# Three reorderings around the experts and the attention of a two-layer backbone step

**Trace summary.** One profiled execution on the slowest core, in us unless ns is written; L12 is line 12 of the kernel. 1 busy time (PEld: TensorE's weight loads), 2 busy tenths in 40 slices (PEclk: granted clock), 3 DMA queues, 4 the chain that ended last, 5 costly groups with the idle time before them and its releaser, 6 DMA issues.

```text
span 1829.2 us, 30770 instructions
## 1 busy us (share of the span) xinstructions
PE 1659.2 (91%) x13341; PEld 769.2 (42%) x13341; DVE 600.4 (33%) x1159; ACT 364.5 (20%) x764; POOL 313.2 (17%) x403
## 2 busy tenths in 40 slices
PE   4999788499999999999899688894999999999997
PEld 1888465133333333332278466582233333333322
DVE  4387565211011011111386477555111210210102
ACT  3477732000000000000232266411000000000000
POOL 1134201100110110111031188201101101111110
PEclk9999889699999999999899799896999999999999
DMA  9411635999999999999520401326999999999993
GB/s 353 147 70 47 251 143 225 407 381 385 394 407 412 402 405 404 410 406 365 218 83 1 190 24 47 116 92 254 350 400 389 405 410 397 406 415 399 406 347 115
DMA packets 57933, 524.98 MB, mean 287 GB/s; under 512 B 12607, under 2 KB 12895, under 8 KB 25038
## 3 DMA queue, kind: packets, MB, share of 16 engines
q1 hardware_dynamic: 47808, 490.36, 66.2%
q0 software_dynamic: 8176, 27.08, 5.3%
q10 hardware_dynamic: 1822, 5.64, 0.8%
HBM read 500.50 MB, written 22.55 MB: 286 GB/s over the span
## 4 chain that ended last, share of the span: by engine, by line
PE 80%; DVE 9%; DMA 4%; ACT 4%; issue 2%; POOL 1%; SPq 0%; DVEq 0%; POOLq 0%; ACTq 0%
PE ps L970 36%; PE ps L974 18%; PE ps L889 4%; PE ps L1231 4%; DMA W<-x_hat,gi_c 2%; PE ps L899 2%; PE ps L1260 2%; DMA ring<-in_mod_w 1%; PE ps L1277 1%; PE ps L1293 1%; PE ps L793 1%; PE ps L997 1%; PE ps L1115 1%; PE ps L1137 1%; PE ps L1116 1%
## 5 line engine op out<-in xcount | busy, mean ns | idle before, releaser
L970 PE MATMUL ps<-ring,W 128*32 128x512 f32 x4608 | 554.3, 599 | 3.9 <-issue 2.6
L974 PE MATMUL ps<-ring,W 128*16 128x512 f32 x2304 | 302.0, 596 | 0.0
L970 PEld LDWEIGHTS ps<-ring,W 128*32 128x32 f32 x4608 | 146.4, 111 | 335.8 <-issue 333.7
L1316 ACT ACTIVATE W<-ps 128x512 f32<-128x512 f32 (+5 forms) x136 | 71.3, 541 | 890.0 <-PE ps L1012 707.7
L1846 DVE TENSOR_TENSOR W<-ps,amod 128x1024 f32<-128x1024 f32 (+1 forms) x32 | 28.5, 891 | 487.0 <-PE ps L997 365.2
L970 PE MATMUL ps<-over_rows,W 128*32 128x512 f32 x1536 | 182.7, 593 | 0.0
L974 PEld LDWEIGHTS ps<-ring,W 128*16 128x16 f32 x2304 | 68.0, 98 | 178.8 <-issue 178.8
L1855 DVE TENSOR_TENSOR W<-ps,W 128x1024 f32<-128x1024 f32 x16 | 19.6, 1225 | 278.1 <-PE ps L974 278.1
L974 PE MATMUL ps<-over_rows,W 128*16 128x512 f32 x768 | 100.0, 592 | 0.0
L970 PEld LDWEIGHTS ps<-over_rows,W 128*32 128x32 f32 x1536 | 48.3, 110 | 108.1 <-issue 107.7
L626 POOL DMA_INDIRECT x_mid<-W,si_l x14 | 20.1, 1436 | 363.9 <-DVE W L1866 299.5
(11 more groups left out here) (293 smaller groups left out, 2229.0 us busy)
## 6 DMA issues: line engine op xcount, KB each, us to landing
ring<-in_moe_w_down SPq DMA_DIRECT2D x52, 2048.0 KB, 11.7
ring<-in_moe_w_up SPq DMA_DIRECT2D x48, 2048.0 KB, 13.3
ring<-in_moe_w_gate SPq DMA_DIRECT2D x44, 2048.0 KB, 11.3
ring<-in_mod_w SPq DMA_DIRECT2D x48, 1024.0 KB, 7.6
over_rows<-in_moe_w_gate SPq DMA_DIRECT2D x20, 2048.0 KB, 11.1
over_rows<-in_moe_w_up SPq DMA_DIRECT2D x16, 2048.0 KB, 11.8
over_rows<-in_moe_w_down SPq DMA_DIRECT2D x12, 2048.0 KB, 13.0
ring<-in_rg_w_in SPq DMA_DIRECT2D x8, 1024.0 KB, 19.0
```

What stands on the lines that cost most here:

```text
L970: nc.tensor.matmul(ps[q * CG:(q + 1) * CG, bank + n, :], lat(q, k), expert_slots(slots[q // 2], 1)[:, 0, cols], start=(k == 0), stop=(k == ...
L974: mm = nc.tensor.matmul(ps[q * CG:q * CG + CC, bank + 2, :], ctx(a, k), expert_slots(slots[a], 1)[:, 0, h * D + n * 512:h * D + (n + 1) * ...
L1316: nc.scalar.activation(out, in_, ACT.Copy).then_inc(done, n)
```

**Timings so far.**

| what | value |
| --- | --- |
| median of 3 runs | 1832.52 us (1831.05 to 1832.76) |
| profiled execution, its own time as the span from first to last instruction | 1829.2 us |
| TensorE matmul busy | 1659.2 us (91%) |
| VectorE busy | 600.4 us (33%) |
| ScalarE busy | 364.5 us (20%) |
| GpSimd busy | 313.2 us (17%) |
| moved by DMA | 524.98 MB, mean 287 GB/s |
| chain that ended last | PE 80%, DVE 9%, DMA 4%, ACT 4%, issue 2%, POOL 1% |

**Task.**

```python
def _expert_choice_moe(xn, w_router, w_gate, w_up, w_down):
    aff = jax.nn.softmax(jnp.dot(xt, w_router), axis=-1)
    g, idx = lax.top_k(aff.T, cap)                # each expert picks its tokens
    xe = xt[idx]
    h = jax.nn.silu(jnp.einsum('ecd,edf->ecf', xe, w_gate)) * jnp.einsum('ecd,edf->ecf', xe, w_up)
    ye = jnp.einsum('ecf,efd->ecd', h, w_down) * g[..., None]
    out = jnp.zeros_like(xt).at[idx.reshape(-1)].add(ye.reshape(-1, D))

for layer in range(DEPTH):                        # DEPTH = 2
    hp, hs = _modulate(xp, ...), _modulate(xs, ...)
    # layer 0: _recurrent_mixer; layer 1: _qkv, rotary, attention;
    #          new_k, new_v (the context keys and values) are outputs
    xp, xs = xp + mp[2] * yp, xs + ms[2] * ys
    xp = xp + mp[5] * _expert_choice_moe(_modulate(xp, ...), *moe)
    xs = xs + ms[5] * _expert_choice_moe(_modulate(xs, ...), *moe)
```

**Change tried.**

- `pms`: attention units 0 and 1 use the buffers outside `qn`, units 2 and 3 those over it.
- First pair of a layer: the rows of pair 1 are turned between the steps of the up product, not of the gate product.
- Layer 0: the inputs of the next norm and the rests of the first four slices of the projection weights are formed after the last pair's `hidden` and ahead of its `output`; before, three of them came after the output and the fourth after the last rows.
- Attention: VectorE waits for the key and value stores ahead of unit 3, not ahead of unit 0.

```diff
-        pms = (pm[:, 0], pm[:, 1], pg[:, 0], pg[:, 1])
+        pms = (pg[:, 0], pg[:, 1], pm[:, 0], pm[:, 1])
...
-                for s in gate_up(8, at, 0, 0):
+                for _ in gate_up(8, at, 0, 0):
+                    pass
+                for s in gate_up(16, at, 3, 0):
                     if s < 3:
                         x_turn(1, s)
-                for _ in gate_up(16, at, 3, 0):
-                    pass
...
-            def experts(layer):
+            def experts(layer, before_last=None):
...
                     if rows_left:
                         x_mod(i + 2, par)
+                    if not more and before_last is not None:
+                        before_last()
                     output(i, y, more)
...
             route(0)
-            experts(0)
...
-            norm_inputs(2, 1)
-            qkv_rest(range(3))
+            def rests_ahead():
+                norm_inputs(2, 1)
+                qkv_rest(range(4))
+
+            experts(0, rests_ahead)
...
             last_rows(0, normed)
-            qkv_rest([3])
             scaled(3)
...
             eng.wait_ge(sink_ok, 1)
-            eng.wait_ge(kv_stored, 32)
             for i in range(NU + 3):
+                if i == 3:
+
+                    eng.wait_ge(kv_stored, 32)
                 if i < NU:
```

**Estimate beforehand.** TensorE was taken to bound the kernel, with 80% of the chain that ended last. Terms 10.6 + 2.2 + 6 + 6 = 24.8 us, less 1 us, gave 1808.7 us; range 1803 to 1816.

**Outcome.** New time over old: 0.984, so faster.

The changed kernel took 1804.02 us (median of four runs, 1799.87 to 1804.47) against 1831.78 us before (four runs, 1830.24 to 1832.76): a ratio of 0.984, 95% interval 0.9827 to 0.9853. A second timing gave 1801.81 against 1831.56 us, ratio 0.9846 (0.9828 to 0.9865). It is 28 to 30 us faster; 23.8 us had been forecast.

What follows compares the result with a forecast made beforehand.

Steps and rivals of the forecast that it cites:

- Turns, layer 0: Layer 0, second pair's rows turned one product later: 8.1 us wait, 0.9 and 1.6 us of slower pace go, 10.6 us.
- Turns, layer 1: Layer 1, second pair's rows turned one product later: TensorE's wait of 2.17 us for them goes, 2.2 us.
- Rests ahead of the last output: End of layer 0: rests fit VectorE's idle time; TensorE's 4.46 us wait and about 1.5 us of VectorE work go, 6 us.
- Attention: Start of attention: the first three units hide most of the rest of the value store's wait, 6 us expected.
- The 1 us taken off for gains that a later wait eats: Whole kernel: 1 us subtracted from the summed gains because a later wait would eat some of them.
- the way named for a slower kernel: TensorE outruns the first pairs' weights, and rests awaiting late projection weights hold the last output: 1836 us; slower 0.02.

**Why the prediction had the direction and missed the size.**

The main cause is the one foreseen: at three places TensorE's waits, and at one of them VectorE's work too, no longer stand on the path to the end. Each part alone saved its share, 10.3 us with only the turns moved, 8.2 us with only attention changed, 8.1 us with only the rests moved, in sum 26.6 us; all together saved 27.8 us in one timing and 29.75 in another, which agrees within the intervals. The largest single piece is layer 0's wait for the second pair's rows: that stretch became 11.3 us shorter. The forecast was 23.8 us. Its terms, one by one, against the stretches of one pair of profiles, which differ by 31.2 us:

- **Turns, layer 0: 10.6 us forecast, 11.3 measured.** Turning the second pair's rows one product later took TensorE's wait for them away. Right, reason and size. The wait of 8.12 us went, and the pace behind it came back. How much of it is pace shows where the turns were put only one step later: TensorE still waited, 3.17 us, but ran at the higher pace behind that, and the stretch was 8.0 us shorter than before, although only 8.12 - 3.17 = 4.95 us of waiting was gone. So about 3 us of the 11.3 is pace; 2.5 us had been put in for it. Row by row it is 2.7 us behind the wait; another 0.5 us lies in the first products, ahead of the wait (4.50 us before, 4.04 after), and came by luck.
- **Turns, layer 1: 2.2 us forecast, 2.24 measured.** Right, with some luck: where only the rests were moved, the same wait was 2.94 us, the pace fell behind it, and the stretch took 53.67 us where the kernel before took 51.86, against 49.62 in the changed kernel, 4.05 us more than with the turns moved.
- **Rests ahead of the last output: 6 us forecast, 9.4 measured.** This is the step that failed most. The mechanism was right: the four rests (weight minus its rounded part, formed by VectorE) fit into VectorE's idle time and the output did not move. The term was mis-sized, since it was built on TensorE's one visible wait of 4.46 us and 1.5 us of VectorE's later work for which no row was named. But the stretch behind the last output is paced by VectorE, so its removed work is the measure: three rests and a small step less, 5.54 us; the fourth rest, 2.41 us (shown, in one run, by putting that one back); and 1.5 us that no run isolates. These fall ahead of the first modulated rows, where eight products of TensorE took 6.02 us before and twelve take 5.32 now: that is read as TensorE keeping its pace, once it no longer idles.
- **Attention: 6 us forecast, 8.7 measured.** Also too small: no working led to the 6 us, which lies below the 7.50 us that TensorE stood waiting. Before, TensorE's scores of units 0 and 1, of unit 2, the modulation product and the scores of unit 3:

```profile
1029.98 3.09 PE L1260 MATMUL ps<-W 64*128 64x256 f32 x16 [0.69 <-ACT W L1316]
1040.57 1.66 PE L1260 MATMUL ps<-W 64*128 64x256 f32 x8 [7.50 <-DVE stat L2125]
1042.16 4.80 PE L793 MATMUL ps<-ring,cond 128*2 128x512 f32 x32
1046.89 0.93 PE L1260 MATMUL ps<-W 64*128 64x256 f32 x8
```

The 7.50 us wait went as a whole: the third unit's scores start right behind the second's. The product of the modulation behind them took 4.02 us instead of 4.80, and by the fourth unit's scores 8.4 us were gained (16.91 us after the first score before, 8.49 after). The wait for the value store came back at unit 3 with 3.23 us on VectorE and 2.29 us on TensorE, but it cost only 0.9 us, which the rest of attention gave back. That wait ended with the store of the new values, 10.6 us after its issue; the store of the new keys, the only one whose source the buffer of unit 3 overwrites, had landed after 6.9 us, some 4 us sooner. The kernel counts both in one semaphore, and no run waited for the keys alone. Two rows of the stretch view, before and after, show what the rest gave back (window; busy us of TensorE, weight loads, VectorE, ScalarE, GpSimd; granted clock; DMA share; GB/s):

```profile
1050.00:1165.00 115.00, 96.79 (x956) 71.06 (x960) 81.16 (x329) 72.54 (x262) 89.30 (x107) 0.97 0.11 38
```

```profile
1019.00:1133.00 114.00, 94.08 (x951) 69.93 (x952) 81.78 (x332) 73.08 (x262) 89.70 (x107) 1.00 0.11 38
```

The granted clock is 0.97 before and 1.00 after, with 2.7 us less TensorE time and about the same busy time on the others. Part of this may be chance, as the other profiles show 0.96 to 0.99 here without the attention change and 0.99 to 1.00 with it. The whole of attention is clear of that: 134.4 to 134.8 us without it, 126.0 to 127.2 with it, over all eight profiles.

- **The 1 us taken off for gains that a later wait eats** was the wrong kind of loss. No later wait ate anything: from the first to the last `hidden` the times agree within 0.21 us in both layers, and TensorE did not outrun the weights, which was the way named for a slower kernel. What was lost, 2.9 us, is pace behind the last turns of layer 1; 1.7 us were gained the same way in layer 0, where the kernel before happened to run at a lower pace in its profile. All the stretches outside the four terms come to a loss of 0.5 us together, so that the 1 us was near by luck. Layer 1's stretch from the last `hidden` to the last output, before and after:

```profile
1787.00:1813.00 26.00, 22.76 (x208) 7.22 (x204) 2.40 (x4) 1.62 (x2) 0.95 (x1) 1.00 0.28 101
```

```profile
1753.00:1782.00 29.00, 25.64 (x208) 7.44 (x204) 2.45 (x5) 1.62 (x2) 0.95 (x1) 0.88 0.25 91
```

The same 208 products, granted clock 1.00 and 0.88. The Trainium skill, "TensorE: Matmul & The Clock Gate", section "Part 1: The HAM clock gate", says that the clock has two levels, 1.2 and 2.4 GHz, and that idling takes it to the lower one; the rows agree with two levels, in that the same sixteen products take 1.90 or 3.64 us.

So the forecast time was 5 to 7 us too long, and the range of 1803 to 1816 us ended too close on that side: 1804.02 us lies just inside it, the second timing's 1801.81 us below it. Two terms failed by their size: the rests, by 3.4 us, as the wrong engine was counted, and attention, by 2.7 us, as it was set below the wait that the trace offered.

**What to carry to other kernels.**

Where an engine works without a pause through a stretch, price a moved instruction by its own length on that engine, not by the wait that another engine shows: here the fourth rest's 2.26 us of instructions cost 2.41 us. Turn rows that come by an indirect transfer late enough for them to have landed: one step later took 5 us off the wait, a whole product later all of it. And when a wait of TensorE goes, add what its pace gives back, here some 3 us for 8 us of waiting; here a stretch elsewhere fell the other way, by 2.9 us.

**What the runs showed of the hardware.**

Whether TensorE's pace falls behind short pauses is not settled by their length alone. Around the last pair's turns it pauses three times, about 1.35, 1.21 and 0.69 us, in every profile. In layer 1 the clock granted to the stretch behind was 0.88 in all five profiles of kernels that turn the second pair's rows later, and 1.00 in the three that do not; in layer 0 it was 1.00 in four profiles, 0.95 in one and 0.89 in three, across both sorts. Nor does the length of one pause settle it. Ahead of the second pair's turns, pauses of 2.17, 2.41 and 3.17 us did not lower the pace, and one of 2.94 us did (with only the rests moved, layer 1): the eight turns took 1.53 us instead of 1.09, and the granted clock of the 9.5 us behind was 0.82. What decides stays open; no run here tells it apart.

The gather of a pair's rows takes long beside the weight stream. The trace's summary of the gathers' transfers in the kernel before, from issue to landing:

```profile
DMA to landing us min/median/max: 4.6/12.0/15.2
```

While TensorE's first pair ran and it waited for the second pair's rows, the transfer engines were busy all of the time in layer 0 (351 to 367 us, 393 GB/s) and 0.87 of it in layer 1 (1281.88 to 1291.91, 340 GB/s). The Trainium skill, "DMA: Bandwidth & Descriptors", section "Issuing engines are not separate DMA queues", says that transfers issued by the different engines run on the same 16 DMA engines and interleave; in layer 0 the second pair's gather was issued at 351.16 us and TensorE went on at 366.59, 15.4 us later, against 10.0 us in layer 1 (1281.88 to 1291.91), which agrees with it, though no run took the weights away.

One row scaling on VectorE at the start of layer 1's projection took 4.22 us before and after (2.69 us with only the rests moved) and 0.75 us in most other places. GpSimd was casting weights beside it, before from 923.10 to 928.22 us, while the scaling ran from 923.53 to 927.75. The Trainium skill, "SBUF — State Buffer", section "SBUF: two separate sides", says that VectorE and GpSimd share a port pair which one holds exclusively for its whole instruction. The row agrees with it; no experiment moved the casts.
